# A streaming-encoder trunk: a mixture of experts with each small expert between the halves of a big one

**Trace summary.** How to read it: one execution, slowest core, us unless ns; L and a number is a source line. 1 busy time by engine, 2 the same in 40 slices (tenths; PEclk the granted TensorE clock), 3 DMA queues, 4 the chain that set the end, 5 groups by cost and what they waited for, 6 DMA issues and landing times.

```text
span 1227.5 us, 16281 instructions
## 1 busy us (share of the span) xinstructions
PE 1154.7 (94%) x6555; PEld 856.1 (70%) x6555; DVE 668.1 (54%) x740; ACT 561.5 (46%) x642; POOL 50.1 (4%) x93
## 2 busy tenths in 40 slices
PE   5989899999999899899999999999999989999995
PEld 5979778888879776684584878548568358386351
DVE  4866655545455332681484798138576057573043
ACT  4772454344444465460463677037355056272131
POOL 8010000000000022000000000000000000000000
PEclk9999999999999899899999999999999999999988
DMA  9632259655554421159999999799999999999992
GB/s 318 185 105 70 65 181 364 214 187 183 180 170 151 142 76 67 65 228 390 413 413 412 412 414 403 295 413 413 411 413 383 370 412 412 413 413 368 414 409 91
DMA packets 116737, 351.08 MB, mean 286 GB/s; under 512 B 8136, under 2 KB 55280, under 8 KB 116656
## 3 DMA queue, kind: packets, MB, share of 16 engines
q1 hardware_dynamic: 115552, 347.11, 73.6%
q0 software_dynamic: 1104, 2.86, 0.8%
HBM read 348.89 MB, written 1.05 MB: 285 GB/s over the span
## 4 chain that ended last, share of the span: by engine, by line
PE 81%; DMA 6%; DVE 6%; ACT 3%; POOL 2%; issue 1%; SPq 0%; POOLq 0%; DVEq 0%; ACTq 0%
PE ps L603 19%; PE ps L605 18%; PE ps L604 18%; PE ps L1699 8%; PE ps L1720 5%; DMA arena_c<-in_o_moe_w_dram 4%; PE ps L1643 2%; DVE all_lo L1886 2%; DMA arena_a<-in_o_moe_w_dram 1%; PE ps L1655 1%; PE ps L1352 1%; ACT all_hi L863 1%; POOL level L721 1%; PE ps L1560 1%; DVE u_act L2314 1%
## 5 line engine op out<-in xcount | busy, mean ns | idle before, releaser
L1886 DVE TENSOR_TENSOR all_lo<-arena_c,all_hi 128x1408 fp32r<-128x1408 f32 (+1 forms) x119 | 169.0, 1449 | 140.4 <-ACT all_hi L863 139.9
L863 ACT ACTIVATE all_hi<-arena_c 128x1408 fp32r<-128x1408 f32 (+1 forms) x119 | 145.2, 1248 | 174.5 <-DMA arena_c<-in_o_moe_w_dram 132.6
L1886 DVE TENSOR_TENSOR all_lo<-arena_a,all_hi 128x1408 fp32r<-128x1408 f32 (+1 forms) x97 | 139.6, 1468 | 72.9 <-ACT all_hi L863 72.8
L863 ACT ACTIVATE all_hi<-arena_a 128x1408 fp32r<-128x1408 f32 (+1 forms) x97 | 120.1, 1260 | 99.2 <-DMA arena_a<-in_o_moe_w_dram 60.1
L603 PE MATMUL ps<-all_hi,xg_hi 128*128 128x512 f32 (+1 forms) x384 | 145.2, 378 | 2.3 <-DVE y_small L2343 1.3
L605 PE MATMUL ps<-all_hi,xg_lo 128*128 128x512 f32 (+1 forms) x384 | 144.3, 376 | 0.0
L604 PE MATMUL ps<-all_lo,xg_hi 128*128 128x512 f32 (+1 forms) x384 | 143.1, 373 | 0.0
L603 PE MATMUL ps<-all_hi,x_hi 128*128 128x512 f32 (+1 forms) x336 | 124.8, 371 | 5.1 <-ACT xn L952 2.4
L1879 DVE TENSOR_TENSOR all_lo<-arena_a,all_hi 128x2048 fp32r<-128x2048 f32 x40 | 91.4, 2289 | 61.1 <-ACT all_hi L856 61.1
L604 PE MATMUL ps<-all_lo,x_hi 128*128 128x512 f32 (+1 forms) x336 | 121.3, 361 | 0.0
L605 PE MATMUL ps<-all_hi,x_lo 128*128 128x512 f32 (+1 forms) x336 | 121.3, 361 | 0.0
(11 more groups left out here) (369 smaller groups left out, 1784.6 us busy)
## 6 DMA issues: line engine op xcount, KB each, us to landing
arena_c<-in_o_moe_w_dram SPq DMA_DIRECT2D x138, 704.0 KB, 10.2
arena_a<-in_o_moe_w_dram SPq DMA_DIRECT2D x118, 704.0 KB, 10.9
arena_c<-in_o_moe_w_dram SPq DMA_DIRECT2D x45, 1024.0 KB, 16.1
arena_a<-in_o_moe_w_dram SPq DMA_DIRECT2D x35, 1024.0 KB, 15.4
arena_c<-in_e_ffn_w_dram SPq DMA_DIRECT2D x36, 512.0 KB, 7.1
arena_a<-in_e_ffn_w_dram SPq DMA_DIRECT2D x30, 512.0 KB, 4.8
arena_a<-in_e_w_in_dram SPq DMA_DIRECT2D x24, 512.0 KB, 8.7
arena_a<-in_o_w_qkv_dram SPq DMA_DIRECT2D x12, 512.0 KB, 4.5
```

The lines of the kernel that those rows point to most:

```text
L863: act.activation(unit(all_hi, st), in_ring(WHERE[v][0] + off, st.size), ACT.Copy).then_inc(hi_done, 1)
L1886: tt(unit(all_lo, st), in_ring(WHERE[v][0] + off, st.size), unit(all_hi, st).bitcast(F32), ALU.subtract).then_inc(lo_done, 1)
```

**Starting point.**

| | before |
|---|---|
| median of 3 runs | 1230.57 us |
| profiled execution: time, span | 1229.5 us, 1227.5 us |
| TensorE matmul busy | 1154.7 us (94%) |
| VectorE, ScalarE busy | 668.1 us (54%), 561.5 us (46%) |
| DMA | 351.08 MB, mean 286 GB/s |
| chain that ended last | PE 81%, DMA 6%, DVE 6%, ACT 3% |

**Task.**

```python
def swiglu(x, w1, w3, w2):
    return (jax.nn.silu(x @ w1) * (x @ w3)) @ w2

def moe_swiglu(xn, w_router, w1, w3, w2):        # D = 1024, FF = 2816, 8 experts, top 2
    ...
    combine = jnp.sum(jax.nn.one_hot(idx, N_EXPERTS, dtype=jnp.float32) * gates[..., None], axis=1)
    y = jnp.zeros_like(xf)
    for e in range(N_EXPERTS):
        y = y + combine[:, e:e + 1].astype(xf.dtype) * swiglu(xf, w1[e], w3[e], w2[e])
    return y.reshape(B, S, D)

        h = h + stick_breaking_mixer(rmsnorm(h, o_norm1[i]), o_w_qkv[i], o_w_out[i])
        h = h + moe_swiglu(rmsnorm(h, o_norm2[i]), o_router[i], o_moe_w1[i], o_moe_w3[i], o_moe_w2[i])
    return rmsnorm(h, final_norm)
```

**Change tried.** The phases of every pair of experts are put in the order of the first pair: first half of the big one, the small one, second half of the big one. The order of endings follows, the last expert to end is the big one at place 6, and the banks and steps of outputs, ways back and scatters move with it. ScalarE takes silu of the gates when the last step of the gates is done, one step before the up part ends; VectorE waits for the last step before it gates. In the attention's projection, VectorE evacuates block i before it splits block i + 3, where it split block i + 4 after block i.

```diff
-    PHASE = [(0, 0), (1, 0), (0, 1)] + [(q, a) for q in range(2, NE) for a in range(2 if big(q) else 1)]
-    ENDING = [1, 0] + list(range(2, NE))
+    PHASE = [p for q in range(0, NE, 2) for p in ((q, 0), (q + 1, 0), (q, 1))]
+    ENDING = [q + k for q in range(0, NE, 2) for k in (1, 0)]
+    LAST_Q = ENDING[-1]
...
+        def gates_step(n):
+            return next(st for st in STEPS if st.kind == "up" and st.n == n and st.part == (DC - 1, 0))
...
-            return {0: (6, 7, 6), 2: (1, 2, 5)}.get(n, range(PARTS))[b]
+            return ((6, 7, 6) if n == 0 else (1, 2, 5) if n % 3 == 2 else (0, 1, 2))[b]
...
-            return 5 if q == 0 else 3
+            return 1 if big(q) and q != LAST_Q else 3
...
-            return 0 if q == 1 else 6
-        SCAT = {q: (5, 4, 0, 1) if big(q) else (2, 5, 4, 0) for q in range(NE - 1)}
-        SCAT[0] = (2, 5, 0, 1)
-        SCAT[NE - 1] = (5, 0, 1, 2)
+            return 6 if big(q) else 0
+        SCAT = {q: (5, 4, 2, 1) if big(q) else (3, 5, 4, 2) for q in range(NE)}
+        SCAT[LAST_Q] = (5, 0, 1, 2)
...
-        SCAT_AT = {q: ((7, (0, 1)), (9, (2, 3))) if big(q) else ((12, (0, 1)), (14, (2, 3))) for q in range(1, NE - 1)}
-        SCAT_AT[0] = ((6, (0, 1)), (8, (2, 3)))
-        BACK_AT = {q: 5 if big(q) else 10 for q in range(1, NE - 1)}
+        SCAT_AT = {q: ((11, (0, 1)), (13, (2, 3))) if big(q) else ((16, (0, 1)), (18, (2, 3))) for q in range(NE - 2)}
+        SCAT_AT[NE - 1] = ((5, (0, 1)), (7, (2, 3)))
+        BACK_AT = {q: 9 if big(q) else 14 for q in range(NE - 2)}
+        BACK_AT[NE - 1], LAST_BACK_AT = 3, 9
...
             q = PHASE[n][0]
-            return [q - 1, q - 2] if q % 2 and q > 1 else []
+            if n == PHASES - 1:
+                return [NE - 1]
+            return [q - 3, q - 2] if q % 2 and q > 1 else []
...
             def silu_up(n):
-                stepped(act, last_step("up", n))
+                stepped(act, gates_step(n))
...
-                    if st.j == 0:
-                        silu_up(st.n + 1)
...
+                if st.kind == "up" and st.j == 2 * DC - 1:
+                    silu_up(st.n)
...
-                    if n == 3:
-                        pe.wait_ge(y_act, y_count(1))
-                        pe.wait_ge(y_vec, y_count(1))
+                    if n % 3 == 0:
+                        pe.wait_ge(y_act, y_count(PHASE[n - 2][0]))
+                        pe.wait_ge(y_vec, y_count(PHASE[n - 2][0]))
...
+                        if k == 0 and after < PHASES:
+                            pe.wait_ge(hTl_ready, TURN0 + PARTS * (after + 1))
+                            if gathered_in(n) is not None:
+                                pe.wait_ge(xgl_ready, 2 * (gathered_in(n) + 1))
                         way_back(q, back_bank(q))
...
-            pe.wait_ge(scat_added, 4 * (NE - 1))
-            scatter(NE - 1)
+            scatter(LAST_Q)
...
-                if i + 1 < N_QK:
-                    split_lo(A_QKV + i + 1 + SPLITS)
+                if i:
+                    split_lo(A_QKV + i + SPLITS)
...
             def gate_up(n):
+                stepped(vec, last_step("up", n))
```

More of the change, by code:

```diff
@@ L414, in trunk @@
         xg_raw = put("xg_raw", [P, DC, SMALL])
+        y_lo_last = over(x_at + 4 * DC * SLOTS)[0]("y_lo_last", [SLOTS, D], F32R)
         assert end[0] <= gain_at
@@ L547, in back_bank @@
         def back_bank(q):
-            return 5 if q == 0 else 3
+            return 1 if big(q) and q != LAST_Q else 3
         def y_bank(q):
-            return 0 if q == 1 else 6
-        SCAT = {q: (5, 4, 0, 1) if big(q) else (2, 5, 4, 0) for q in range(NE - 1)}
-        SCAT[0] = (2, 5, 0, 1)
-        SCAT[NE - 1] = (5, 0, 1, 2)
+            return 6 if big(q) else 0
+        SCAT = {q: (5, 4, 2, 1) if big(q) else (3, 5, 4, 2) for q in range(NE)}
+        SCAT[LAST_Q] = (5, 0, 1, 2)
         TURN_AT, GATHER_AT, GATHER_1_AT = {True: 3, False: 4}, 5, 9
-        SCAT_AT = {q: ((7, (0, 1)), (9, (2, 3))) if big(q) else ((12, (0, 1)), (14, (2, 3))) for q in range(1, NE - 1)}
-        SCAT_AT[0] = ((6, (0, 1)), (8, (2, 3)))
-        BACK_AT = {q: 5 if big(q) else 10 for q in range(1, NE - 1)}
-        BACK_AT[0] = 4
-        LAST_BACK_AT, FIRST_SCATTER = 17, 3
-        SCATTERED = [0] + [q for k in range(1, NE // 2) for q in (2 * k, 2 * k - 1)] + [NE - 1]
+        SCAT_AT = {q: ((11, (0, 1)), (13, (2, 3))) if big(q) else ((16, (0, 1)), (18, (2, 3))) for q in range(NE - 2)}
+        SCAT_AT[NE - 1] = ((5, (0, 1)), (7, (2, 3)))
+        BACK_AT = {q: 9 if big(q) else 14 for q in range(NE - 2)}
+        BACK_AT[NE - 1], LAST_BACK_AT = 3, 9
+        SCATTERED = list(range(NE - 2)) + [NE - 1, LAST_Q]
         NTH = {q: k for k, q in enumerate(SCATTERED)}
         def scattered_in(n):
-            if n == FIRST_SCATTER:
-                return [0]
             q = PHASE[n][0]
-            return [q - 1, q - 2] if q % 2 and q > 1 else []
+            if n == PHASES - 1:
+                return [NE - 1]
+            return [q - 3, q - 2] if q % 2 and q > 1 else []
         def gathered_in(n):
@@ L591, in y_count, with y_rest @@
             return sum(2 if big(k) else 1 for k in ENDING[:ENDING.index(q) + 1])
+        def y_rest(q):
+            return y_lo_last if q == LAST_Q else y_lo
         def used(eng, i, n=None):
@@ L805, in _ @@
             gain_load(o_norm2[0])
-            pool.wait_ge(scat_added, 4 * (NTH[NE - 2] + 1))
+            pool.wait_ge(scat_added, 4 * (NTH[NE - 4] + 1))
             gain_load(final_norm)
@@ L1138, in _ @@
                 if st.kind == "up" and st.n == 1:
-                    if st.j == 0:
-                        silu_up(0)
                     if st.j == 3:
@@ L1151, in _ @@
                         gathered(gathered_in(st.n))
+                if st.kind == "up" and st.j == 2 * DC - 1:
+                    silu_up(st.n)
                 for k in BEHIND.get(s, ()):
                     split_step_hi(STEPS[k])
-            finished(NE - 1)
+            finished(LAST_Q)
             def evac_y(n):
@@ L1669, in scatter @@
                 pe.wait_ge(y_vec, y_count(q))
-                turn = back_last if q == NE - 1 else back
+                turn = back_last if q == LAST_Q else back
+                if k and 0 in parts and not (not big(q) and q < NE - 1):
+                    pe.wait_ge(scat_added, 4 * k)
                 for m in parts:
@@ L1675, in scatter @@
                     if big(q):
-                        for y, first in ((y_hi, True), (y_lo, False)):
+                        for y, first in ((y_hi, True), (y_rest(q), False)):
                             last = mm(ps[:, SCAT[q][m], :], turn[:, t, :], y[:, hf * 512:(hf + 1) * 512], start=first, stop=not first)
@@ L1758, in before_down @@
                     pe.wait_ge(hTl_ready, TURN0 + PARTS * (n + 1))
-                    if n == 1:
+                    if not st.big:
                         pe.wait_ge(silu_done, ACT0 + PARTS * after + 1)
[L1761 to L1764, removed]
+                    elif st.a == 0 and st.q:
+                        pe.wait_ge(y_act, y_count(st.q - 2))
+                        pe.wait_ge(y_vec, y_count(st.q - 2))
                 if after < PHASES:
@@ L1774, in before_down @@
                         if st.j == at:
-                            if k == 0 and (parts[0] == 2 or n == FIRST_SCATTER) and after < PHASES:
-                                pe.wait_ge(hTl_ready, TURN0 + PARTS * (after + 1))
                             scatter(q, parts)
-                if st.q == NE - 1 and st.j == LAST_BACK_AT:
-                    way_back(NE - 1)
+                if n == PHASES - 1 and st.j == LAST_BACK_AT:
+                    way_back(LAST_Q)
             gather(0)
@@ L1815, in scatter_item @@
                 pe.wait_ge(back_ready, k + (NE + 1))
-                pe.wait_ge(y_act, k * 2 + (y_count(NE - 1) + 2))
-                pe.wait_ge(y_vec, k * 2 + (y_count(NE - 1) + 2))
+                pe.wait_ge(y_act, k * 2 + (y_count(LAST_Q) + 2))
+                pe.wait_ge(y_vec, k * 2 + (y_count(LAST_Q) + 2))
                 for m in range(4):
@@ L2340, in finished @@
                         vec.wait_ge(y_act, y_count(q) - 1 + hf)
-                        tt(y_lo[:, cs], ps[:, y_bank(q) + hf, :], y_hi[:, cs].bitcast(F32), ALU.subtract).then_inc(y_vec, 1)
+                        tt(y_rest(q)[:, cs], ps[:, y_bank(q) + hf, :], y_hi[:, cs].bitcast(F32), ALU.subtract).then_inc(y_vec, 1)
                 else:
@@ L2398, in _ @@
                                 add_out(q, parts)
-                        if k == 1 and st.j == SCAT_AT[q + 1][1][0]:
+                        if k == 1 and st.j == SCAT_AT[q - 1][1][0]:
                             places_back(q, tab)
-                    if st.q == NE - 1:
-                        if st.j == SCAT_AT[NE - 3][1][0]:
-                            places_back(NE - 1, tab)
+                    if st.n == PHASES - 1:
+                        if st.j == SCAT_AT[NE - 1][1][0]:
```

(9 more changed lines are left out.)

**After the run.** The edit cost 1.9% of the run time.

The changed kernel takes 1254.89 us (median of 4 runs, 1253.91 to 1255.97) against 1230.94 us: slower by 24.0 us, ratio 1.0193, 95% interval 1.0174 to 1.0212. The profiled span went from 1227.5 to 1253.7 us.

What follows compares the result with a forecast made beforehand. Weight loads near 413 GB/s and TensorE limit in turn. Last small expert at 1072, then 120.9 less 5, 18.4 and 16.6: span about 1223; silu takes off 4, device time adds 3: 1222 us, range 1212 to 1233.

Steps and rivals of the forecast that it cites:

- pieces of the old trace: Last small expert to end: 120.9 us less about 5, a big down part of 18.4, then the close.
- the close: From the last evacuation to the end of the span: 14.6 us, some 2 us longer for a big expert.
- two cycles of 172.4 us each: Second small expert to the last: cycle length unchanged, so starts near 727 and 1072 instead of 779.03 and 1123.77.
- The one run of three big halves: Three 128-slot halves in a row filled the buffers, losing about 6.6 us of loading; the new order removes this run.
- Silu one step sooner: Cuts TensorE's waits for gated activations, 4.4 us in all, and holdups in the stages behind; counted as 4 us.
- The key blocks: Evacuating blocks before the later splits in the attention's projection: worth under 1 us.
- The strongest way to slower: Moved-up small expert starves longer, its pair still ends near 1077, then 151 us and 4: about 1235; slower 0.13.
- new waits at the shared banks: Part of the slower case: 4 us of added waits on top of the last 151 us.

**Why the prediction was wrong.**

The forecast was 1222 us, 9 us faster than before, in a range of 1212 to 1233 us. The kernel took 1254.89 us, 24.0 us slower. The sum left out a wait that no row of the kernel before could show.

**The main cause.** Near the end TensorE stands 15.0 us, from about 1181 to 1196 us, in the down part of the last small expert. It wants a PSUM bank that holds the transposes of the last big half, made at 1175.15. Their evacuation is queued on ScalarE and VectorE behind two splits of weights of the last down part, and those weights, last of all in the order of loads, landed at 1190.8. ScalarE took the evacuation `m_hi` right behind a split that had waited 19.63 us for its load: both engines worked in program order, and the wait in front held up what followed. With those splits put later in their order, and nothing else, the kernel took 1237.53 us: 17.4 of the 24.0 us, with an interval some 5 us wide. The rule that places the splits lets the first four of a down part go as early as there is room for them. It was harmless before, since no big half's down part came directly after a small expert's; the new order has exactly one such place, at the end. The PSUM page of the Trainium skill (PSUM — Partial Sum Buffer, "Engine vs sequencer instructions") says that the queues of ScalarE and VectorE are strict FIFO; the trace agrees, with `m_hi` at 1192.77 right behind the split that had waited 19.63 us.

**From the start of the last small expert on, the forecast added up pieces of the old trace** (120.9 us less 5, then 18.4, then 16.6: 150.9 us). This is the step that failed: it took 172.8 us, 21.9 more. The durations had been measured between other neighbours, and the sum did not ask what the new neighbours queue behind each other. Of the 21.9 us, 15.0 are the wait and some 2.3 us slower matmuls after it; the other 4.6 us are some 2 us each in the rest of the small expert's work and in the last big down part, and 0.9 us in the close. With the splits moved the stretch took 155.9 us (1075.95 to 1231.8), 5 more than the sum. Two readings in the sum were off, and hardly matter: the old cycle began at 950.61 us, not 951.4, and the device time stands 2.0 us above the span of the same execution (1229.5 and 1227.5), not 3.

**The forecast counted two cycles of 172.4 us each**, as before, from the second small expert to the last. They took 178.6 and 176.2 us (starts at 726.09, 904.66, 1080.86), 10 us more together. In each, TensorE waits 3.2 us for the evacuation of the small output, which the new order moves to bank 0, where the next up part begins. After the first of the two its matmuls ran at the lower clock for some 3 us, by my estimate 1.5 us more. A third wait, of 3.1 us, stands in the first pair, where the kernel before waited 1.3 us. With the scatters two or three steps sooner the kernel took 1251.83 us, 3.1 us less, and the two waits were 2.3 us each. The remaining wait lies in the sharing of the bank and in the splits queued ahead of the evacuation; that was read from the trace and not taken away by a run.

**The one run of three big halves goes, the forecast said, and with it the stretch where the loads stalled.** It goes, and nothing is won. The second small expert did start at 726.09, as forecast (727), but that is partly luck: the experts began 5.2 us sooner than before (first small expert at 554.23 instead of 559.38), and with silu and the key blocks as before, and the splits late and the scatters early, the second one started at 729.18. The loads now fall to 297, to 372 and 273, and to 305 and 313 GB/s in windows of 20 us about the start of the three later small experts; before, it was 276 and 354, 295, and 344 GB/s in such windows. The stall belongs to two halves in a row as much as to three. The order of phases with its banks, with the 15 us wait gone, the scatters sooner, and silu and the key blocks put back, took 1244.16 us against 1230.98: it costs 13.2 us. Of 13.7 us between the profiled spans, 4.2 us had been lost when the loads ended, and 9.5 us stand after the last load: a big down part and its scatter follow there now, where the second half of a small one did. How much of this other places for the splits and the banks could win back, no run shows. I had counted the close 2 us longer and otherwise set the end by a sum at TensorE's pace, without asking how much of it would still be left when the loads end.

**Silu one step sooner was counted as 4 us.** In the changed kernel it brought about 1 us or nothing: 1256.05 us with silu where it had been, 1254.89 with it sooner. No run tested it alone without the long wait at the end, which may have taken back a part: the last small expert did start 3.3 us sooner with it, and the wait behind was 15.0 instead of 13.7 us. TensorE's wait for the gated activations even rose, from 4.4 us in 5 waits to 6.8 us in 7. VectorE can gate only after the last step of the up part and behind splits of its own: ahead of gating it now waits 18.3 us in 4 waits for TensorE's last step, where it had waited 15.6 us in 3 for silu.

**"The key blocks are worth under 1 us."** In the kernel before, with this edit alone, the time was 1224.69 against 1230.98 us: 6.3 us faster. The forecast gave no row for it. What these evacuations hold up lies behind the projection: the attention begins behind the last key block, which VectorE evacuated at 413.51 instead of 416.36 us, and the experts come after the attention, the first small one at 556.08 instead of 559.38 us. That the edit reaches the end is measured; the path was read from the traces, and they show 3.3 of the 6.3 us.

**The strongest way to slower** was put at 1235 us, from a small expert that starves longer, so that its pair ends and the last one starts near 1077 us, and "new waits at the shared banks" of 4 us. Both are there: the last small expert started at 1080.86 us, and loads held the chain for 18.1, 16.3 and 17.9 us behind the up parts of the three later ones, against 14.4, 17.8 and 14.2 us before. But the price was far too small, since the stretch from there on was again taken as 151 us and 4.

From the kernel before to the changed one the runs go in three steps: 13.2 us more for the order with its banks, 9.3 us less for silu and the key blocks (1244.16 to 1234.86), 20.0 us more when the splits and the scatters go back to where the change had them (1254.89). That these make 23.9 us proves nothing, as each step begins where the one before it ends. What does bear on it is that parts measured apart agree with those measured together: 17.4 and 3.1 us against 20.0, and 6.3 us and about 1 us against 9.3, within what such differences can be told.

**What to carry to other kernels.**

When phases change places, list for each in-order engine what now stands ahead of the evacuations that TensorE waits for, and from which load each of these waits; a prefetch that is harmless in one order can block the engine in another. Durations of pieces from the old trace can be summed only where their neighbours stay the same. With loads and matmuls near balance, look at how much work is left after the last load, and give serial stretches in front of the loads more weight than their few waits suggest.

**What the runs showed of the hardware that was not expected.**

A long wait cost more than its own length. After the 15.0 us in which TensorE stood, the granted clock was 0.50 from 1196 to 1200 us, and the first 8 matmuls of the down part took 3.61 us, where 8 of the same take 1.87 us a few us later (1201.64). With the way back before them (0.69 instead of 0.37 us in the run without the wait) and the scatter behind them (1.32 instead of 1.12 us), this is some 2.3 us more. 0.50 is the lower of the clock's two levels, 1.2 GHz. The Trainium skill (TensorE: Matmul & The Clock Gate, "What's actually happening") says that an idle TensorE is held at 1.2 GHz; the trace agrees, with 0.50 from 1186 to 1196 us, where TensorE ran nothing, and on to 1200. The windows of the changed kernel in which this is seen:

```profile
1186.00:1196.00 10.00, 0.00 (x0) 0.00 (x0) 4.05 (x6) 5.14 (x7) 0.00 (x0) 0.50 0.83 332
1196.00:1200.00 4.00, 3.97 (x10) 1.05 (x10) 2.57 (x3) 0.10 (x1) 0.00 (x0) 0.50 0.08 6
1200.00:1206.00 6.00, 5.65 (x22) 2.23 (x20) 3.20 (x6) 0.00 (x0) 0.08 (x1) 0.94 0.96 363
```

Wait and restart are 17.3 us. In the run with the splits put later the stretch from the last small expert to the end was 16.9 us shorter (155.9 against 172.8 us), and the time 17.4 us.

Short waits did this in two cases out of three. TensorE stood 3.07 us before 671.63, and 3.23 us both before 851.39 and before 1028.12 us, for the small output. After the first two, matmuls of 128x512 took 0.63 us apiece for some 3 us where they take 0.40 us a little later; after the third they took 0.39 to 0.40 us at once. The windows around the second and the third:

```profile
840.00:860.00 20.00, 16.77 (x69) 9.46 (x66) 12.55 (x11) 5.70 (x5) 0.00 (x0) 0.91 1.02 415
...
1020.00:1040.00 20.00, 16.77 (x78) 11.62 (x77) 14.90 (x12) 7.56 (x7) 0.00 (x0) 1.00 1.02 414
```
